# High and low part of the compression weights as one moving operand of 256 columns

## The edit

The high and low parts of a ring slot become the two halves of one tile. In each step of the compression one matmul takes high and low w1 side by side as 256 moving columns against the high tokens, and a second takes the high w1 (128 columns) against the low tokens: 32 matmuls in place of 48 for each m. The accumulator is now 65x256, its right half being high tokens by low w1. ScalarE copies 256 columns instead of 128, and the transposition becomes two accumulating f32 matmuls against the identity, which also add the halves. The PSUM columns of the later results move accordingly.

```diff
-    w_hi = [sb(ctx, f"w_hi{i}", [P, CHUNK], F32R) for i in range(RING)]
-    w_lo = [sb(ctx, f"w_lo{i}", [P, CHUNK], F32R) for i in range(RING)]
+    w_both = [sb(ctx, f"w_hi_lo{i}", [P, 2, CHUNK], F32R) for i in range(RING)]
+    w_hi, w_lo = ([w[:, x, :] for w in w_both] for x in range(2))
...
-            self.hid = [sb(stack, f"nsa_hid{m}", [N_WIN + 2, P]) for m in range(2)]
+            self.hid = [sb(stack, f"nsa_hid{m}", [N_WIN + 2, 2 * P]) for m in range(2)]
...
-                last = product(pe, bank[self.CMP[m]][0:N_WIN + 2, 0:P], self.kc[m][0][:, tok], self.kc[m][1][:, tok],
-                               w_hi[slot][:, w], w_lo[slot][:, w], jj == 0, jj == CMP_BLOCK // 2 - 1)
+                end = jj == CMP_BLOCK // 2 - 1
+                if end:
+                    self.lower_part(pe, m, slot, tok, w)
+                last = pe.matmul(bank[self.CMP[m]][0:N_WIN + 2, 0:2 * P], self.kc[m][0][:, tok], w_both[slot][:, :, w],
+                                 start=jj == 0, stop=end)
+                if not end:
+                    self.lower_part(pe, m, slot, tok, w)
             last.then_inc(chunk_used, 1)
 
+        def lower_part(self, pe, m, slot, tok, w):
+            pe.matmul(bank[self.CMP[m]][0:N_WIN + 2, 0:P], self.kc[m][1][:, tok], w_hi[slot][:, w], start=False, stop=False)
+
         def turn_hidden(self, pe, m):
+
             pe.wait_ge(self.hid_ready.sem, self.hid_ready.at(m + 1))
-            pe.transpose(bank[self.CMP[m]][:, P:P + N_WIN + 2], self.hid[m][:, :], ident[0:N_WIN + 2, 0:N_WIN + 2])\
-                .then_inc(self.hid_turned.sem, 1)
+            for x in range(2):
+                last = pe.matmul(bank[self.CMP[m]][:, S:S + N_WIN + 2], self.hid[m][:, x * P:(x + 1) * P],
+                                 ident[0:N_WIN + 2, 0:N_WIN + 2], start=x == 0, stop=x == 1)
+            last.then_inc(self.hid_turned.sem, 1)
...
-            act.activation(self.hid[0][:, :], bank[self.CMP[0]][0:N_WIN + 2, 0:P], ACT.Copy).then_inc(self.hid_ready.sem, 1)
+            act.activation(self.hid[0][:, :], bank[self.CMP[0]][0:N_WIN + 2, 0:2 * P], ACT.Copy).then_inc(self.hid_ready.sem, 1)
```

More of the change, by code:

```diff
@@ L2218, in compress @@
                 tok = slice(2 * jj, 2 * jj + (N_WIN + 1) * CMP_STRIDE + 1, CMP_STRIDE)
-                last = product(pe, bank[self.CMP[m]][0:N_WIN + 2, 0:P], self.kc[m][0][:, tok], self.kc[m][1][:, tok],
-                               w_hi[slot][:, w], w_lo[slot][:, w], jj == 0, jj == CMP_BLOCK // 2 - 1)
+                end = jj == CMP_BLOCK // 2 - 1
[5 more added lines that the diff above has]
+                    self.lower_part(pe, m, slot, tok, w)
             last.then_inc(chunk_used, 1)
+        def lower_part(self, pe, m, slot, tok, w):
+            pe.matmul(bank[self.CMP[m]][0:N_WIN + 2, 0:P], self.kc[m][1][:, tok], w_hi[slot][:, w], start=False, stop=False)
         def turn_hidden(self, pe, m):
             pe.wait_ge(self.hid_ready.sem, self.hid_ready.at(m + 1))
-            pe.transpose(bank[self.CMP[m]][:, P:P + N_WIN + 2], self.hid[m][:, :], ident[0:N_WIN + 2, 0:N_WIN + 2])\
-                .then_inc(self.hid_turned.sem, 1)
+            for x in range(2):
+                last = pe.matmul(bank[self.CMP[m]][:, S:S + N_WIN + 2], self.hid[m][:, x * P:(x + 1) * P],
+                                 ident[0:N_WIN + 2, 0:N_WIN + 2], start=x == 0, stop=x == 1)
+            last.then_inc(self.hid_turned.sem, 1)
         def compressed_keys(self, pe):
             pe.wait_ge(self.hid_kept.sem, self.hid_kept.at(1))
-            pe.matmul(bank[self.CMP[0]][:, S:S + N_WIN], sm("w2_k"), self.hid_k[:, :], start=True, stop=True).then_inc(self.cmp_done.sem, 1)
+            pe.matmul(bank[self.CMP[0]][:, 0:N_WIN], sm("w2_k"), self.hid_k[:, :], start=True, stop=True).then_inc(self.cmp_done.sem, 1)
         def compressed_values(self, pe):
@@ L2234, in compressed_values @@
             for g in range(GROUPS):
-                last = pe.matmul(bank[self.CMP[1]][0:2 * PAD, S + g * DH:S + (g + 1) * DH],
+                last = pe.matmul(bank[self.CMP[1]][0:2 * PAD, g * DH:(g + 1) * DH],
                                  self.hid_v[:, g, :, :].rearrange("p e c -> p (e c)"), sm("w2_v"), start=True, stop=True)
@@ L2564, in act @@
             act.wait_ge(chunk_used, c0 + self.W1 + 1)
-            act.activation(self.hid[0][:, :], bank[self.CMP[0]][0:N_WIN + 2, 0:P], ACT.Copy).then_inc(self.hid_ready.sem, 1)
+            act.activation(self.hid[0][:, :], bank[self.CMP[0]][0:N_WIN + 2, 0:2 * P], ACT.Copy).then_inc(self.hid_ready.sem, 1)
             round_for(act, c0 + 7)
             act.wait_ge(chunk_used, c0 + self.W1 + 2)
-            act.activation(self.hid[1][:, :], bank[self.CMP[1]][0:N_WIN + 2, 0:P], ACT.Copy).then_inc(self.hid_ready.sem, 1)
+            act.activation(self.hid[1][:, :], bank[self.CMP[1]][0:N_WIN + 2, 0:2 * P], ACT.Copy).then_inc(self.hid_ready.sem, 1)
             for m in range(2):
                 act.wait_ge(self.hid_turned.sem, self.hid_turned.at(m + 1))
-                act.activation(self.bias[:, m:m + 1], bank[self.CMP[m]][:, P + N_WIN + 1:P + N_WIN + 2], ACT.Copy)\
+                act.activation(self.bias[:, m:m + 1], bank[self.CMP[m]][:, S + N_WIN + 1:S + N_WIN + 2], ACT.Copy)\
                     .then_inc(self.hid_bias.sem, 1)
@@ L2574, in act @@
                 if m == 0:
-                    act.activation(self.hid_k[:, :], bank[self.CMP[m]][:, P:P + N_WIN], ACT.Silu, bias=self.bias[:, m:m + 1])\
+                    act.activation(self.hid_k[:, :], bank[self.CMP[m]][:, S:S + N_WIN], ACT.Silu, bias=self.bias[:, m:m + 1])\
                         .then_inc(self.hid_kept.sem, 1)
@@ L2578, in act @@
             act.wait_ge(self.cleared.sem, self.cleared.at(1))
-            by_group = bank[self.CMP[1]][:, P:P + GROUPS * WIN].rearrange("p (g c) -> p g c", g=GROUPS)[:, :, 0:N_CMP]
+            by_group = bank[self.CMP[1]][:, S:S + GROUPS * WIN].rearrange("p (g c) -> p g c", g=GROUPS)[:, :, 0:N_CMP]
             for e in range(2):
@@ L2589, in act @@
                 last = act.activation(self.kcmp[rows, :, e, 0:N_CMP],
-                                      bank[self.CMP[0]][rows, S:S + GROUPS * WIN].rearrange("p (g c) -> p g c", g=GROUPS)[:, :, 0:N_CMP],
+                                      bank[self.CMP[0]][rows, 0:GROUPS * WIN].rearrange("p (g c) -> p g c", g=GROUPS)[:, :, 0:N_CMP],
                                       ACT.Copy)
@@ L2596, in act @@
                 last = act.activation(self.vcmp[rows, :, e * DH:(e + 1) * DH],
-                                      bank[self.CMP[1]][rows, S:S + GROUPS * DH].rearrange("p (g d) -> p g d", g=GROUPS), ACT.Copy)
+                                      bank[self.CMP[1]][rows, 0:GROUPS * DH].rearrange("p (g d) -> p g d", g=GROUPS), ACT.Copy)
             last.then_inc(self.cmp_kept.sem, 1)
```

## The computation

```python
def compress(t, pe, w1, w2):             # t: (B, 256, 4, 64)
    blocks = t[:, tok_idx] + pe[:, None, :]          # 15 blocks of 32 tokens per group
    flat = blocks.transpose(0, 1, 3, 2, 4).reshape(B, n_cmp, G, CMP_BLOCK * DK)
    return jax.nn.silu(flat @ w1) @ w2               # w1: 2048x128, w2: 128x64

k_cmp = compress(k_c, cmp_pe[0], cmp_w1[0], cmp_w2[0])
v_cmp = compress(v_c, cmp_pe[1], cmp_w1[1], cmp_w2[1])
```

## The kernel as it stood

| | before |
|---|---|
| median of 3 runs | 994.77 us (992.99 to 995.16) |
| the profiled execution | 995.35 us, span 993.4 us |
| TensorE matmuls busy | 958.4 us, 96% of the span |
| VectorE / ScalarE / GpSimd busy | 635.4 / 556.7 / 137.7 us |
| chain that ended last | PE 83%, DVE 7%, ACT 6%, issue 2% |
| granted TensorE clock | 0.992 |

### One profiled run, no edit

How to read it: one execution, slowest core, us unless ns; L and a number is a source line. 1 busy time by engine, 2 the same in 40 slices (tenths; PEclk the granted TensorE clock), 3 DMA queues, 4 the chain that set the end, 5 groups by cost and what they waited for, 6 DMA issues and landing times.

```text
span 993.4 us, 14211 instructions
## 1 busy us (share of the span) xinstructions
PE 958.4 (96%) x5636; PEld 806.8 (81%) x5636; DVE 635.4 (64%) x1136; ACT 556.7 (56%) x918; POOL 137.7 (14%) x170
## 2 busy tenths in 40 slices
PE   5998999999999999999999999999998999999986
PEld 4875788888888777688888888999987899988865
DVE  4767687774446455568775454874678566477782
ACT  5676565543434666655553344654686446377771
POOL 0557000000000000000000034343013002211100
PEclk9999999999999999999999999999999999999999
DMA  8722445555454424146455554234332643321201
GB/s 339 267 98 85 171 170 175 204 177 207 170 206 143 159 85 166 50 156 223 170 197 190 207 207 170 101 126 157 128 107 107 231 164 133 127 87 58 72 22 42
DMA packets 21922, 150.30 MB, mean 151 GB/s; under 512 B 2528, under 2 KB 2656, under 8 KB 4448
## 3 DMA queue, kind: packets, MB, share of 16 engines
q1 hardware_dynamic: 21856, 149.40, 42.4%
HBM read 148.35 MB, written 1.05 MB: 150 GB/s over the span
## 4 chain that ended last, share of the span: by engine, by line
PE 83%; DVE 7%; ACT 6%; issue 2%; POOL 2%; DMA 1%; SPq 0%; DVEq 0%; ACTq 0%
PE bank L191 17%; PE bank L193 17%; PE bank L192 17%; PE bank L1165 12%; PE bank L1166 6%; ACT w_hi L157 2%; DVE w_lo L161 1%; PE bank L931 1%; PE bank L2283 1%; PE bank L1606 1%; PE bank L2292 1%; PE bank L763 1%; PE bank L2307 1%; PE bank L955 1%; PE bank L944 1%
## 5 line engine op out<-in xcount | busy, mean ns | idle before, releaser
L161 DVE TENSOR_TENSOR w_lo<-raw,w_hi 128x2048 fp32r<-128x2048 f32 x122 | 280.8, 2304 | 143.7 <-ACT w_hi L157 143.7
L157 ACT ACTIVATE w_hi<-raw 128x2048 fp32r<-128x2048 f32 x136 | 259.5, 1911 | 111.8 <-PE bank L193 111.8
L1165 PE MATMUL bank<-h,w_hi 128*128 128x512 f32 x512 | 181.2, 396 | 0.0
L1166 PE MATMUL bank<-h,w_lo 128*128 128x256 f32 x512 | 144.3, 282 | 0.0
L191 PE MATMUL bank<-h,w_hi 128*128 128x256 f32 x448 | 129.6, 289 | 0.7 <-DVE nsa_kcv L2630 0.7
L192 PE MATMUL bank<-h,w_hi 128*128 128x256 f32 x448 | 125.2, 279 | 0.0
L193 PE MATMUL bank<-h,w_lo 128*128 128x256 f32 x448 | 125.0, 279 | 0.0
L1165 PEld LDWEIGHTS bank<-h,w_hi 128*128 128x128 f32 x512 | 96.2, 188 | 23.4 <-issue 0.2
L191 PE MATMUL bank<-w_hi,mlp_u_hi 128*128 128x512 f32 x256 | 101.0, 395 | 0.0
L193 PE MATMUL bank<-w_hi,mlp_u_lo 128*128 128x512 f32 x256 | 100.4, 392 | 0.0
L192 PE MATMUL bank<-w_lo,mlp_u_hi 128*128 128x512 f32 x256 | 99.4, 388 | 0.0
(11 more groups left out here) (388 smaller groups left out, 1654.0 us busy)
## 6 DMA issues: line engine op xcount, KB each, us to landing
raw<-in_chunks SPq DMA_DIRECT2D x136, 1024.0 KB, 4.8
xres<-in_x SPq DMA_DIRECT2D x2, 512.0 KB, 5.9
raw<-in_chunks SPq DMA_DIRECT2D x2, 512.0 KB, 7.8
out<-final_xn SPq DMA_DIRECT2D x2, 512.0 KB, 2.6
ml_z<-in_ml SPq DMA_DIRECT2D x1, 896.0 KB, 6.3
even_const<-in_even SPq DMA_DIRECT2D x1, 576.0 KB, 15.0
small<-in_small SPq DMA_DIRECT2D x1, 559.5 KB, 13.5
final_gain<-in_fnorm SPq DMA_DIRECT2D x1, 512.0 KB, 3.6
```

The lines of the kernel that those rows point to most:

```text
L157: act.activation(w_hi[slot][:, :], raw[slot][:, :], ACT.Copy).then_inc(hi_ready, 1)
L161: dve.tensor_tensor(w_lo[slot][:, :], raw[slot][:, :], w_hi[slot][:, :].bitcast(F32), ALU.subtract).then_inc(lo_ready, 1)
L1165: pe.matmul(dst[:, :], w_hi[slot][:, cols], h[:, k, :, :], start=(k == 0), stop=False)
L1166: last = pe.matmul(dst[:, 0:S], w_lo[slot][:, cols], h[:, k, 0, :], start=False, stop=(k == KT - 1))
```

## A guess before measuring

The prediction took TensorE to bound the kernel here: 3.6 us less in the compression steps, some 0.4 us more for the turns, 3.2 us less in sum. It forecast 991.7 us, with 8 chances in 10 between 990.0 and 993.6.

## Measured

New time over old: 0.9964, so close to no change.

| | before | after |
|---|---|---|
| median of 8 runs each | 994.33 us (992.92 to 995.2) | 990.64 us (988.52 to 992.36) |
| ratio after / before | | 0.9964, 95% interval 0.9954 to 0.9975 |
| the profiled execution | 995.35 us, span 993.4 us | 988.75 us, span 987.0 us |
| PE busy, matmul instructions recorded | 958.4 us, 5636 | 953.1 us, 5610 |
| mean granted TensorE clock of the profiled execution | 0.992 | 0.995 |

The kernel became 3.7 us faster at the medians; the interval of the ratio makes that 2.5 to 4.6 us.

A forecast was written before the change was run, and what follows sets the result against it.

The forecast's parts named there:

- TensorE bounds the stretch: From the compression to the program's end TensorE waits only a few microseconds, so time taken from its stream reaches the end.
- A cost for each instruction, presumably the stationary load, sets the pace at 128 columns: In the compression, 128-column matmuls start 0.115 us apart, 256-column ones in the projection 0.118; halving columns buys next to nothing.
- Steps of 0.233 us in place of 0.345: Each compression step falls from three matmuls to 0.118 plus 0.115 us; over 32 steps 3.6 us less.
- The turn adds about 0.4 us for both: Two f32 matmuls replace each 0.11 us transposition, adding 0.1 to 0.3 us each, some 0.4 for keys and values together.
- The copy by ScalarE, twice as wide, stays hidden: Half a value projection lies between ScalarE's wider copy and the matmuls replacing the transposition, so it costs nothing.
- A few tenths may come back in the attention loop: Part of the gain, a few tenths of a us, may return as waits on ScalarE and VectorE, which exist already.
- The sum: Compression steps 3.6 us less, against some 0.4 us more for replacing the transpositions: 3.2 us less, 991.7 us.
- the 65-column load might not hide behind a stream: In the compression, 256 columns against the strided load cost 0.17 us; the gain would be only 1.4 us.
- the two-part moving operand, with the gap of a chunk between its halves, streams at half speed: Each wide compression matmul takes 0.235 us, a step 0.35; nothing is gained, the dearer transposition is paid: 995.4 us.

## Review

### Why the prediction held, and which of its terms was off

**The main cause.** In the compression each matmul had a new stationary operand of 65 token columns read 16 elements apart. Loading it sets a pace of 0.115 us from start to start, while 128 moving columns need only about 0.06: that is where the starts came to when the 65 columns were read side by side. Under a matmul with 256 moving columns that load is almost hidden. So putting high and low w1 side by side removes 32 loads with their matmuls and pays almost nothing for the width: 3.48 us less in the two compressions, less 0.66 us for the dearer turn of the hidden sums. Splitting the wide matmuls again, with all else of the change kept, brought those 3.48 us back and the time to 994.89 us, against 994.92 us of the kernel before.

**TensorE bounds the stretch, so what leaves its stream reaches the end: right.** Matching instructions of the two traces stay 7.2 us apart from the first scores for some 88 us of attention loop; no wait was added.

**A cost for each instruction, presumably the stationary load, sets the pace at 128 columns: the presumption is right, the way to it was partly luck.** The prediction set 256-column matmuls of the projection, 0.118 us apart, beside 128-column ones of the compression, 0.115 us apart, and took one cost per instruction for both. But the two load different stationary operands, and their paces have different causes. The projection's is that of its columns: matmuls with 512 of them start 0.233 us apart, twice as much. The compression's is that of its load. That the two came out alike is chance; each was still the right price for its part of the new step.

With 64 moving columns in the compression the starts stayed 0.115 us apart. With 33 stationary columns instead of 65 they came to 0.06 us; with all 65 side by side in memory they came to 0.06 us too, and the kernel took 989.06 us against 994.24. It is the strided load that costs. The Trainium skill ("Advanced Engine Details and Errata", Memory Cachelines) says that SBUF reads which touch another 16-byte line each time pay a penalty. A stride of 64 bytes is such a read, and the traces agree: 0.115 against 0.06 us. With only these two strides run, that the line is the reason isn't shown.

The Trainium skill ("TensorE: Matmul & The Clock Gate", LDWEIGHTS) gives about P / 1.2 ns for a load of P columns, an estimate of 54 ns for 65. The contiguous load fits under the 0.06 us measured; the strided one paces at 0.115 us, about twice the estimate, and there the measurement decides.

**Steps of 0.233 us in place of 0.345, 3.6 us in all: right.** The wide starts are 0.23 us apart, and the compressions gave 3.48 us.

**The turn adds about 0.4 us for both: wrong in size.** It adds 0.66 us (6.04 to 6.70 us in the stretch that holds both turns; 0.67 with the wide matmuls split again). The prediction allowed 0.1 to 0.3 us for each; each costs 0.33 more, 0.44 in place of 0.11, as two f32 matmuls are four instruction records, about 0.11 us each, where the transposition was one of 0.11. No row of the prediction gave a price for them, though the trace of the kernel before has such rows. Each of these is one f32 matmul in the program, recorded as two instructions:

```profile
853.24 0.59 PE L2199 MATMUL bank<-nsa_ksw,const 128*128 128x256 f32 x2
853.67 0.59 PE L2200 MATMUL bank<-nsa_ksw,nsa_const 128*128 128x256 f32 x2
```

It takes 0.43 us (853.24 to 853.67) with 256 moving columns, where an fp32r matmul of the projection with as many takes 0.118.

**The copy by ScalarE, twice as wide, stays hidden: right.** It takes 0.38 us in place of 0.27 and starts at 846.45 us after the change, ten microseconds ahead of the turn at 856.66.

**A few tenths may come back in the attention loop: nothing did up to 88 us behind the first scores.** From there on the two profiled executions differ in granted clock and can't be compared to a tenth.

**The sum.** Forecast were 3.2 us less and 991.7 us; the stretch gives 2.88 us less, and the medians of 8 runs 3.7 us less, 990.64 us, with an interval of 2.5 to 4.6 us that holds both. (994.77 less 3.2 is 991.6; no term stands for the last tenth.) The remaining 0.8 us between stretch and medians lies within the spread. The granted clock may account for it: its mean is 0.9936 over the 8 executions of the changed kernel and 0.9925 over 39 of the kernel before in other rounds, and among those 39 an execution takes about 0.7 us less for each 0.001 more of granted clock, which makes some 0.8 us, an estimate. Whether the change or chance raised the clock is not shown.

**The ways to a smaller gain: none came about.** That the 65-column load might not hide behind a stream, so that a wide matmul costs 0.17 us (1.4 us gained), would have made steps of about 0.29 us. It is ruled out by steps of 0.23 us, and by 0.24 us with both matmuls wide. The starts behind a wide matmul are 0.17 us apart in the changed kernel, but those behind a narrow one then only 0.06; with both wide all are 0.12. That the two-part moving operand, with the gap of a chunk between its halves, streams at half speed (0.235 us for each wide matmul, 995.4 us) is ruled out by the same.

### What to carry to other kernels

Look at the distance between matmul starts for different numbers of moving columns under the same stationary operand. Where fewer columns don't shorten it, suspect the stationary load; a run with fewer or contiguous stationary columns shows it. Then columns can be added under the same load almost free, up to where their own stream takes as long, here at about 256. Ask next why the load is dear: here its stride. Reading the 65 columns side by side was worth 5 us, more than the change. It would leave the change little to gain, by an estimate: three narrow matmuls at 0.06 us take as long as a wide one at 0.118 and a narrow one at 0.06. What producing such a layout costs was not tried. A sum moved into the transposition is paid by instructions, and an f32 matmul here counts as two.

### What the runs showed of the hardware that was not expected

- A stationary load of 65 columns 64 bytes apart held matmuls at 0.115 us from start to start, the same load contiguous at 0.06 us, and 33 columns at that stride at 0.06 us too, where 128 moving columns may be what is left to wait for. The record of such a load lasted 208, 136 and 135 ns at the median.
- The pace of the strided load did not follow the granted clock: with 64 moving columns the starts were 0.114 us apart at a clock of 0.51 as well as at 1.00, while f32 matmuls just behind went from 0.43 to 0.85 us. Whether it holds with 128 moving columns was not seen.
- A moving operand in two parts of 128 fp32r columns, 8 KB apart, streamed as fast as a contiguous one: 0.12 us for the 256 columns, with both matmuls of the step wide.
- With 64 moving columns in place of 128, PE is recorded busy throughout both compressions, and still the granted clock fell: 0.51 in the last 1.25 us of the first, 0.59 and 0.60 of 2.4 GHz in the stretches behind them, which is mostly at 1.2 GHz, against 1.00 with 128 columns. Leaving out half of the streamed columns made the kernel slower, 997.24 us against 994.92. Busy time in the trace doesn't say that the clock will be kept.
- The half-clock stretches elsewhere (near 345 us and 954 us) came in one of the two profiled executions and not in the other, and moved the span by 3.0 and 0.8 us, the first as much as the change itself. Three or four microseconds are read from matched stretches at clock 1.00, or from medians of several runs, and not from two spans.
